# Splitting each 512-column matmul into two of 256 columns with the same stationary operand

**Profile.** One profiled execution on the slowest core, in us unless ns is written; L12 is line 12 of the kernel. 1 busy time (PEld: TensorE's weight loads), 2 busy tenths in 40 slices (PEclk: granted clock), 3 DMA queues, 4 the chain that ended last, 5 costly groups with the idle time before them and its releaser, 6 DMA issues.

```text
span 2800.6 us, 34813 instructions
## 1 busy us (share of the span) xinstructions
PE 2772.3 (99%) x12476; PEld 2297.9 (82%) x12476; DVE 1576.3 (56%) x1771; ACT 1263.5 (45%) x1408; POOL 51.5 (2%) x74
## 2 busy tenths in 40 slices
PE   7999999999999999999999999999999999999999
PEld 5888888888888888888878888888888888888887
DVE  6676555565555455555576755555655555554554
ACT  5445444444443344344364455444444443443443
POOL 0001100000000000000000010000000000000000
PEclk9999999999999999999999999999999999999999
DMA  7544455555555555555555544555555555555553
GB/s 289 195 179 156 170 198 204 197 211 189 187 194 189 188 189 187 194 195 184 192 211 191 184 158 177 200 194 199 211 192 182 193 195 183 194 187 190 193 191 139
DMA packets 76457, 535.63 MB, mean 191 GB/s; under 512 B 8720, under 2 KB 8720, under 8 KB 13104
## 3 DMA queue, kind: packets, MB, share of 16 engines
q1 hardware_dynamic: 71776, 515.99, 51.3%
q0 software_dynamic: 4560, 17.96, 2.0%
HBM read 531.81 MB, written 2.10 MB: 191 GB/s over the span
## 4 chain that ended last, share of the span: by engine, by line
PE 96%; DVE 1%; DMA 1%; issue 1%; ACT 1%; DVEq 1%; POOL 0%; SPq 0%; ACTq 0%; POOLq 0%
PE acc L343 31%; PE acc L345 31%; PE acc L344 31%; PE tr L368 2%; DMA raw<-weights 1%; PE tr L432 1%; PE acc L400 1%; PE tr L415 0%; DVE w_lo L846 0%; DMA y<-memT_in 0%; ACT w_hi L585 0%; DVEq L971 0%; ACT b_hi L671 0%; DVEq L901 0%; ACT rows L658 0%
## 5 line engine op out<-in xcount | busy, mean ns | idle before, releaser
L846 DVE TENSOR_TENSOR w_lo<-raw,w_hi 128x1024 fp32r<-128x1024 f32 x976 | 1194.3, 1226 | 1174.4 <-ACT w_hi L585 1169.9
L585 ACT ACTIVATE w_hi<-raw 128x1024 fp32r<-128x1024 f32 x976 | 1034.6, 1061 | 1492.6 <-PE acc L345 1481.9
L343 PE MATMUL acc<-w_hi,a_hi 128*128 128x512 f32 x2560 | 1005.0, 393 | 3.0 <-issue 3.0
L345 PE MATMUL acc<-w_hi,a_lo 128*128 128x512 f32 x2560 | 996.6, 389 | 0.0
L344 PE MATMUL acc<-w_lo,a_hi 128*128 128x512 f32 x2560 | 996.3, 389 | 0.0
L344 PEld LDWEIGHTS acc<-w_lo,a_hi 128*128 128x128 f32 x2560 | 480.8, 188 | 101.9 <-issue 3.4
L345 PEld LDWEIGHTS acc<-w_hi,a_lo 128*128 128x128 f32 x2560 | 480.6, 188 | 100.3
L343 PEld LDWEIGHTS acc<-w_hi,a_hi 128*128 128x128 f32 x2560 | 480.7, 188 | 99.1 <-DVE w_lo L846 0.7
L343 PE MATMUL acc<-w_hi,b_hi 128*128 128x512 f32 x1344 | 527.3, 392 | 14.3 <-DVE b_lo L998 14.3
L344 PE MATMUL acc<-w_lo,b_hi 128*128 128x512 f32 x1344 | 524.6, 390 | 0.0
L345 PE MATMUL acc<-w_hi,b_lo 128*128 128x512 f32 x1344 | 524.4, 390 | 0.0
(11 more groups left out here) (92 smaller groups left out, 659.8 us busy)
## 6 DMA issues: line engine op xcount, KB each, us to landing
raw<-weights SPq DMA_DIRECT2D x488, 1024.0 KB, 4.8
y<-memT_in POOLq DMA_DIRECT2D x12, 512.0 KB, 7.0
bias<-bias_in POOLq DMA_DIRECT2D x24, 256.0 KB, 4.8
rows<-mem_in POOLq DMA_DIRECT2D x2, 2048.0 KB, 13.0
x<-x_in SPq DMA_DIRECT2D x1, 2048.0 KB, 18.8
out<-x SPq DMA_DIRECT2D x4, 512.0 KB, 5.0
qT<-sguT_in POOLq DMA_DIRECT2D x2, 256.0 KB, 13.1
qT<-gains_in POOLq DMA_DIRECT2D x2, 192.0 KB, 14.7
```

Source lines behind the costliest of these rows:

```text
L343: pe.matmul(o, hi[:, kt + k, tok], wh, start=first and k == 0, stop=False)
L345: mm = pe.matmul(o, lo[:, kt + k, tok], wh, start=False, stop=last and k == HALF_KT - 1)
L585: act.activation(w_hi[:, h % SPLIT_SLOTS, :], raw[:, slot, part * HALF:(part + 1) * HALF], ACT.Copy).then_inc(hi_ready, 1)
L846: dve.tensor_tensor(w_lo[:, h % SPLIT_SLOTS, :], raw[:, slot, part * HALF:(part + 1) * HALF], w_hi[:, h % SPLIT_SLOTS, :].bitcast(F32), AL ...
```

**Starting point.**

| what | value |
|---|---|
| device time, median of 3 runs (lowest to highest) | 2802.2 us (2801.0 to 2802.21) |
| the profiled execution: its own span | 2800.6 us |
| PE (matmul) busy, instructions | 2772.3 us (99%), 12476 |
| PEld (weight load) busy, instructions | 2297.9 us (82%), 12476 |
| DVE busy | 1576.3 us (56%) |
| ACT busy | 1263.5 us (45%) |
| share of PE in the chain that ended last | 96% (L343, L344 and L345 31% each) |
| matmuls of L343, L344 and L345 | 3 x (2560 + 1344) = 11712 |
| DMA | mean 191 GB/s |

**Reference program.**

```python
def hybrid_layer(x, mem, ...):
    h = rms_norm(x, norm_mix)
    z = h @ w_in
    ...                               # spatial gating, attention, cross-attention
    mkv = rms_norm(mem, mem_norm) @ w_mem_kv
    ...
    y = (g[:, :, 0] * (y_sgu @ w_br_sgu)
         + g[:, :, 1] * (y_attn @ w_br_attn)
         + g[:, :, 2] * (y_mem @ w_br_mem))
    x = x + y @ w_out
    a, b = jnp.split(rms_norm(x, norm_ffn) @ w_gate_up, 2, axis=-1)
    return x + (jax.nn.silu(a) * b) @ w_down
```

**Change tried.** Each product into a bank is issued as two matmuls, one for each half of the bank's 512 columns, with the same stationary operand. Only the very first of a group has `start`, and both halves of the last have `stop`.

```diff
                     for t in range(TB):
-                        o = acc[acc_i][:, t, :]
                         tok = slice(t * P, (t + 1) * P)
-                        pe.matmul(o, hi[:, kt + k, tok], wh, start=first and k == 0, stop=False)
-                        pe.matmul(o, hi[:, kt + k, tok], wl, start=False, stop=False)
-                        mm = pe.matmul(o, lo[:, kt + k, tok], wh, start=False, stop=last and k == HALF_KT - 1)
+                        for st, mv, at in ((hi, wh, 0), (hi, wl, 1), (lo, wh, 2)):
+                            for j in range(2):
+                                side = slice(j * SEQ, (j + 1) * SEQ)
+                                mm = pe.matmul(acc[acc_i][:, t, side], st[:, kt + k, tok], mv[:, side],
+                                               start=first and k == 0 and at == 0 and j == 0,
+                                               stop=last and k == HALF_KT - 1 and at == 2,
+                                               skip_group_check=True)
                 mm.then_inc(half_used, 1)
```

**Estimate beforehand.** The prediction took TensorE to bound the kernel from end to end; 11712 extra matmuls of 13.3 ns add 156 us, 2802 + 156 = 2958 us, between 2880 and 3110 us.

**After the run.** Slower: a run takes 5.8% more time than it did.

The split kernel takes 2963.27 us (median of 4 runs, 2962.25 to 2964.61) against 2802.05 us (4 runs) before. The ratio is 1.0576, with a 95% interval of 1.0563 to 1.059: 161.2 us slower. The forecast was 2958 us, between 2880 and 3110 us, slower.

What follows compares the result with a forecast made beforehand.

Steps and rivals of the forecast that it cites:

- The pitch of the matmuls is the time: TensorE bounds the kernel: its chain of waits is 96% matmuls, so the pitch of 11712 matmuls sets the time.
- The loads double, since a stationary operand that repeats is loaded again: Products using the same `hi` tile in succession each load it, 2560 at L343 and 2560 at L344, so loads double.
- 13.3 ns is a fixed cost, and a slower stream hides it: Each full-clock matmul pays 13.3 ns beyond its columns, hidden at half clock; 256 columns then have a 120 ns pitch.
- The rival, a rate limit on the moving columns: Weight columns are read at 226.7 / 512 ns each; halves take 113.3 ns, time stays 2802 us; within 0.2%: chance 0.14.
- The 13.3 ns are the part of a load that a full-rate stream leaves no room for: In each full-clock matmul, the 13.3 ns beyond its columns was read as the unhidden part of its weight load.
- A load's 188 ns is a latency, and it just fits behind 256 columns: Loads can follow 0.11 us apart, so they fit the 120 ns pitch; needing 10 ns more would add 234 us.
- the main term: In the split products, 11712 extra matmuls of 13.3 ns each add 156 us.

**Why the prediction was right.**

The main cause: in even streams of matmuls (all of one size) whose stationary operand has 128 columns, each matmul takes its moving columns at 2.4 GHz plus 13.3 ns, and the change doubled the matmuls over the same columns. Three sizes lie on one line: 226.7 ns for 512 columns before, 173.3 ns when only 384 of them were moved, and 120 ns for the halves of 256. 11712 extra matmuls of 13.3 ns are 156 us of the 161.2 us lost.

- *The pitch of the matmuls is the time.* Right. PE is 98% of the chain of waits after; VectorE and ScalarE did the same work in the same time and waited longer.
- *The loads double, since a stationary operand that repeats is loaded again.* Right: 11712 loads more. When the order was changed so that only 1 in 6 matmuls repeats the operand of the one ahead, where 4 in 6 did, the kernel took 2962.93 us, the same.
- *13.3 ns is a fixed cost, and a slower stream hides it.* Right, in size too: 120 ns was forecast and 120 ns is in the trace, and at half clock a pair takes the 426.7 ns of one whole matmul. The rival, a rate limit on the moving columns, would have left the time at 2802 us; the time itself refutes it, and the 173.3 ns of 384 columns, where the rival has 170 ns, do so once more. The price is less exact where sizes are mixed: with only one of the three products split the kernel took 2861.1 us, 15.4 ns for each extra matmul, with pitches of 112 to 120 ns for 256 columns and 230 to 236 ns for 512.
- *The 13.3 ns are the part of a load that a full-rate stream leaves no room for.* Supported for the changed kernel and not settled in general. With 64 stationary columns instead of 128 the split kernel's pitch fell from 120 to 113.3 ns, half of the extra, and its time to 2819.4 us, though the same cut halved the output rows too. But with 512 moving columns the same cut raised the mean pitch from 226.7 to 230 ns and the time from 2800.8 to 2835.5 us, which contradicts a plain price for each loaded column. What the 13.3 ns are made of stays open; the forecast needed only that each matmul pays them.
- *A load's 188 ns is a latency, and it just fits behind 256 columns.* Right. With the cut at column 320 instead of 256 the loads of these products came as close as 108 ns, 12 ns under the pitch of the halves; behind only 192 columns they no longer fit, and the kernel took 3175.9 us. The weight load's busy share of 99% in the kernel after is therefore made of overlapping latencies and does not show that loads set the pitch.

The Trainium skill, in "TensorE: Matmul & The Clock Gate", section "LDWEIGHTS (loading the stationary operand)", puts a load at its columns / 1.2 ns, by estimate 107 ns for 128 columns. The 108 ns between loads in the kernel cut at column 320 agree with it; the recorded duration of one load, 188 to 192 ns, does not. The same page, section "Back-to-back issue gap", gives an isolated matmul 2.5 ns beyond its columns at full clock; by that the change would have cost an estimated 29 us, and the measured 13.3 ns each decide against using it for a stream in which every matmul loads 128 columns.

What the forecast left out is 5 us, and it is the sum of larger terms. TensorE pauses three times in the middle of the program, for 1.6, 2.2 and 1.4 us before and for 4.0, 3.6 and 4.1 us after, as the last numbers of these rows of the two timelines show (first three before, last three after):

```profile
968.37 0.39 PE L343 MATMUL acc<-w_hi,a_hi 128*128 128x512 f32 x1 [1.58 <-issue]
1410.18 0.49 PE L343 MATMUL acc<-w_hi,b_hi 128*128 128x512 f32 x1 [2.19 <-DVE b_lo L998]
2356.57 0.39 PE L343 MATMUL acc<-w_hi,a_hi 128*128 128x512 f32 x1 [1.41 <-issue]
...
1017.84 0.79 PE L345 MATMUL acc<-w_hi,a_hi 128*128 128x256 f32 x2 [4.04 <-issue]
1490.10 0.79 PE L345 MATMUL acc<-w_hi,b_hi 128*128 128x256 f32 x2 [3.64 <-DVE b_lo L1001]
2487.75 0.79 PE L345 MATMUL acc<-w_hi,a_hi 128*128 128x256 f32 x2 [4.13 <-issue]
```

In all, TensorE is idle for 33.0 us after where it was for 28.3 us (span less PE busy), 4.7 us more. After each of the three longer pauses the matmuls run at a granted clock of 0.50 for a while; before, only those behind the pause of 2.2 us did. In these stretches (PEclk is the third number from the end) the first is of the kernel before, the others of the kernel after:

```profile
1411.00:1414.50 3.50, 3.50 (x10) 2.73 (x9) 1.82 (x3) 0.57 (x2) 0.74 (x2) 0.51 0.93 372
...
1017.90:1021.30 3.40, 3.40 (x16) 3.40 (x17) 0.00 (x0) 0.00 (x0) 0.00 (x0) 0.50 0.72 296
1488.90:1495.70 6.80, 5.60 (x26) 5.60 (x27) 2.33 (x4) 1.22 (x4) 1.19 (x3) 0.50 0.94 377
2485.60:2492.40 6.80, 4.65 (x22) 4.66 (x23) 0.37 (x1) 0.26 (x1) 0.00 (x0) 0.50 0.40 157
```

Over the whole program 83 of the changed matmuls start at 0.50 and together take 8.1 us more than they would at 1.00; before, it was 19 matmuls and 3.8 us, so the clock costs another 4.3 us. The two make 9.0 us, and by subtraction the other distances give back about 4 us. So the main term was right, but that the forecast missed by only 5 us is in part luck.

Why the pauses are longer is not shown. The packets of the instruction queue rose from 84 to 148, and the idle "issue" time of the first product from 3.0 to 8.2 us; but with one product of three split the packets were 106 and this idle time 1.6 us, so it does not simply grow with the program.

**What to carry to other kernels.**

Read the cost of a matmul from the pitch at both clock levels: 226.7 ns against the 213.3 ns of the columns, with nothing extra at half clock, gave the 13.3 ns that predicted the split to 5 us. Where every matmul loads its own 128 stationary columns, keep the moving side as wide as the bank allows, for narrower pieces pay 13.3 ns each here. A piece shorter than the 108 ns between loads pays more: with the cut at column 320, which leaves a piece of 192 columns, the kernel took 3175.9 us where equal halves took 2963.3 us. Issuing two matmuls with the same stationary operand one after the other saved no load in this kernel.

**What the runs showed that had not been expected.**

- Fewer stationary columns can be slower: 512 moving columns with 64 instead of 128 stationary columns had distances of 224 to 236 ns, 230 on average, against an even 226.7, and the kernel took 2835.5 us against 2800.8 us.
- Matmuls of two sizes in one stream do not keep the pitches that each size has alone: with one product of three split, 112 to 120 ns for 256 columns (120 alone) and 230 to 236 ns for 512 (226.7 alone).
- A matmul can start while its own load is still on record: with 320 and 192 columns the long one starts 85 ns after its load (1500.22 to 1500.31 us), although loads are 108 ns apart and 190 ns long.
- In that kernel the time is lost beside the long matmul (170 ns for 320 columns), not the short one (88 ns for 192).
